# A decoder layer's FFN down-projection, turned round: activations stationary, weights moving

## Chip, core and metric

One NeuronCore of one Trainium2 chip runs the whole layer in one launch. The metric is the device time of that launch in microseconds (us). Five engines work from queues of their own and meet through semaphores: TensorE (PE), VectorE (DVE), ScalarE (ACT), GpSimd (POOL) and SyncE (SP, which here only starts DMAs).

## What is computed

A hybrid decoder layer on 256 tokens with model width 2048: an input projection, latent attention beside a gated recurrence, a merge, cross-attention to 256 memory rows, and a convolutional FFN of width 5632. The change touches only the FFN and the end:

```python
h = rmsnorm(x, g_pre_ffn[l])
up = causal_dwconv(h @ w_up[l], w_fconv[l], b_fconv[l])
gate, val = jnp.split(up, 2, axis=-1)
x = x + rmsnorm((jax.nn.gelu(gate, approximate=True) * val) @ w_down[l], g_post_ffn[l])
```

`rmsnorm(x, g)` is x / sqrt(mean(x*x) + 1e-6) * g over the 2048 features of a token. All is float32.

## The kernel before

**Layout.** Activations live feature-major: a "feature tile" has 128 features on the partitions and 256 tokens along the free axis. `hsp` and `asp` hold 16 such tiles each, split in two parts that add up to the float32 value: the first 256 columns are the high part (rounded to fp32r), the last 256 the low part.

**Weights.** They stream through a ring of four slots of up to 2048 columns: SP loads a piece into `raw`, ACT writes its high part to `wsp` (`hi`, line 822), DVE the low part (`lo`, line 1176), and PE multiplies. `piece` (line 286) loads into a slot as soon as the piece that was four earlier has its low part. `hi` for the pieces c = 2 and 3 of a round waits for `gemm_step` of everything before the round (line 819); for c = 4 and 5 (the first two of the next round) it waits for c = 0 and 1 of this round (line 817). So a round's first two pieces are split during the round before, its last two after it has begun.

**One product.** `feature_tile` (line 406) takes a 128x128 block of a weight as the stationary operand and issues two matmuls per block: the high weights over [x high | x low], 512 columns, and the low weights over x high alone, 256 columns. Three of the four partial products are so formed in 768 columns. ACT copies the cross half of the bank (`cross`, line 824) and DVE adds it to the other half (`add`, line 1179). `token_tile` (line 419) does the same with the operands exchanged, in the key/value up-projection and one cross-attention product.

**FFN.** `GROUPS` (line 43) cuts the 44 tiles of the hidden width into 16, 16 and 12. For each group an up phase makes hidden tiles two at a time into `asp` (conv, gelu, product on POOL, split into high and low), then a down phase (`dn_round`, PE line 779) forms the 16 output tiles of that group, four per round, one bank and one piece each; a piece holds 128 output columns of all the group's hidden rows. The results are summed over the groups in `big_a`. The first down round does 2 tiles up to the group's last two hidden tiles before it waits for those (lines 782 to 787).

**The first up round** of group 0 ends with `norm(4 * KT)` on PE (line 656): it sums the squares of x over partitions with a matmul against ones, into bank 4, for the scale of the norm before the FFN. POOL adds up those squares (line 1724). DVE's `rms(7, ...)` (lines 1207 to 1212) then turns the sum into a scale, `rms_ready` 7; `UR` is multiplied by it.

**The end.** POOL squares and adds the 16 result tiles (lines 1704, 1707) as they come; after the last PE sums over partitions (`norm(5 * KT)`), DVE computes the scale on 128x256 elements (lines 1197 to 1201), DVE and POOL multiply (1614, 1730), DVE applies the gain and adds x in `big_b` (1618), PE transposes 32 blocks (798), ACT copies eight banks (1162) and SP stores four times 512 KB (380).

## Time and profile before

| | us |
|---|---|
| three runs, median (lowest, highest) | 1876.27 (1875.63, 1879.04) |
| profiled execution, first to last instruction | 1877.5 |
| PE busy in it | 1798.7 (96%) |
| DVE busy | 1215.4 (65%) |
| ACT busy | 973.1 (52%) |
| POOL busy | 334.2 (18%) |
| mean DMA rate | 172 GB/s |

The page gives no time of the profiled execution but its span. The span is 1.2 us above the median of the runs and inside their spread. An engine is "busy" in this table while an instruction of its own is in it; matmuls overlap each other in the records, so the distance between two starts, not a record's length, says what one costs. "PEclk" is the granted TensorE clock as a share of 2.4 GHz.

### The profile page before, as it was taken

The numbers are of one execution on the slowest core, as the hardware profiler recorded it, in microseconds if no ns is written. First come the engines' busy times: TensorE is split into PE (matmuls) and PEld (weight loads), VectorE is DVE, ScalarE is ACT, GpSimd is POOL, SyncE is SP. The second block draws the span as 40 slices with busy tenths as digits, with TensorE's granted clock in tenths as the row PEclk, the third lists the DMA queues.
The fourth block names the chain that finished last, engine by engine and source line by source line (L and its number), as shares of the span: only waits on it lengthen the run. The fifth ranks groups of instructions, "written<-read, shape, count | busy, mean of one in ns | idle before, by whom it ended". The sixth has DMA issues, their size and how long they took to land.

```text
span 1877.5 us, 29213 instructions
## 1 busy us (share of the span) xinstructions
PE 1798.7 (96%) x10026; PEld 1547.0 (82%) x10026; DVE 1215.4 (65%) x1508; ACT 973.1 (52%) x1265; POOL 334.2 (18%) x375
## 2 busy tenths in 40 slices
PE   6999999999999999999998779999999999999995
PEld 5788888888888888888887558888888888888884
DVE  5666665455688874447465568776457776567776
ACT  5555555453577664445345545555345554345552
POOL 0001110000244431112243360010000000000074
PEclk9999999999999999999999879999999999999997
DMA  6544445656555565666645225657645667656561
GB/s 216 185 134 135 134 157 175 206 174 195 157 190 183 179 197 189 195 192 209 198 147 168 91 68 179 200 179 185 196 157 187 194 185 199 195 171 194 162 169 45
DMA packets 344230, 322.50 MB, mean 172 GB/s; under 512 B 5792, under 2 KB 334196, under 8 KB 343412
## 3 DMA queue, kind: packets, MB, share of 16 engines
q1 hardware_dynamic: 339124, 314.51, 53.7%
q10 hardware_dynamic: 5056, 7.34, 1.1%
q8 instruction: 29, 0.48, 0.1%
q14 instruction: 21, 0.17, 0.0%
HBM read 319.73 MB, written 2.10 MB: 171 GB/s over the span
## 4 chain that ended last, share of the span: by engine, by line
PE 86%; DVE 6%; ACT 3%; issue 2%; POOL 2%; DMA 0%; ACTq 0%; DVEq 0%; POOLq 0%
PE ps L414 80%; ACT wsp L822 2%; DVE wsp L1176 2%; POOL scr L1724 2%; PE ps L430 1%; PE ps L571 1%; PE ps L570 1%; PE ps L619 1%; DVE hsp L1472 1%; PE ps L477 1%; DVE big_b L1466 1%; DVE big_b L1618 0%; DVE scr L1197 0%; DMA big_a<-in_x 0%; PE ps L584 0%
## 5 line engine op out<-in xcount | busy, mean ns | idle before, releaser
L414 PE MATMUL ps<-hsp,wsp 128*128 128x512 f32 (+1 forms) x6432 | 1157.2, 341 | 19.7 <-DVE wsp L1176 8.6
L414 PEld LDWEIGHTS ps<-hsp,wsp 128*128 128x128 f32 x6432 | 992.1, 189 | 175.0 <-issue 14.0
L1176 DVE TENSOR_TENSOR wsp<-raw,wsp 128x2048 fp32r<-128x2048 f32 (+2 forms) x312 | 707.7, 2287 | 232.9 <-ACT wsp L822 230.1
L822 ACT ACTIVATE wsp<-raw 128x2048 fp32r<-128x2048 f32 (+2 forms) x312 | 580.5, 1884 | 13.8 <-PE ps L414 10.2
L414 PE MATMUL ps<-asp,wsp 128*128 128x512 f32 (+1 forms) x2816 | 505.5, 341 | 9.0 <-DVE scr L1295 4.4
L414 PEld LDWEIGHTS ps<-asp,wsp 128*128 128x128 f32 x2816 | 435.8, 190 | 75.9 <-DVE scr L1295 4.7
L833 ACT ACTIVATE cr<-ps 128x256 f32<-128x256 f32 x337 | 126.7, 381 | 546.2 <-PE ps L414 525.0
L1758 POOL TENSOR_TENSOR scr<-scr 128x256 f32<-128x256 f32 x44 | 34.2, 797 | 630.0 <-DVE scr L1556 630.0
L1184 DVE TENSOR_TENSOR cr<-ps,cr 128x256 f32<-128x256 f32 x140 | 56.9, 420 | 105.3 <-ACT cr L833 104.6
L1110 ACT ACTIVATE scr<-scr,par 128x256 f32<-128x256 f32 x88 | 48.2, 595 | 63.3 <-DVE scr L1545 63.3
L1678 POOL TENSOR_TENSOR scr<-scr 128x256 f32<-128x256 f32 x16 | 28.6, 1787 | 256.7 <-ACT scr L968 256.7
L1184 DVE TENSOR_TENSOR scr<-ps,cr 128x256 f32<-128x256 f32 x76 | 30.1, 417 | 59.9 <-ACT cr L833 59.8
L1550 DVE SCALAR_TENSOR_TENSOR scr<-scr,par 128x255 f32<-128x255 f32 x88 | 42.6, 484 | 27.5 <-ACT scr L1110 27.2
L1724 POOL TENSOR_TENSOR scr<-scr 128x256 f32<-128x256 f32 x48 | 46.6, 970 | 75.6 <-ACT scr L1031 40.0
L1184 DVE TENSOR_TENSOR big_a<-ps,cr 128x256 f32 (+1 forms) x64 | 25.7, 420 | 50.2 <-ACT cr L833 50.1
L897 ACT ACTIVATE scr<-scr,st 128x128 f32<-128x128 f32 (+1 forms) x32 | 14.3, 448 | 69.2 <-DVE st L1323 69.2
L430 PE MATMUL ps<-wsp,asp 128*128 128x512 f32 (+1 forms) x256 | 47.7, 342 | 0.0
L1143 ACT ACTIVATE asp<-scr 128x256 f32 (+1 forms) x44 | 18.4, 418 | 53.2 <-POOL scr L1758 53.2
L430 PEld LDWEIGHTS ps<-wsp,asp 128*128 128x128 f32 x256 | 40.1, 190 | 5.8
L1707 POOL TENSOR_TENSOR scr<-scr 128x256 f32<-128x256 f32 x32 | 42.4, 1324 | 3.8 <-POOL scr L1704 2.5
L1584 DVE TENSOR_TENSOR asp<-scr,asp 128x256 f32 (+1 forms) x44 | 18.9, 429 | 35.9 <-ACT asp L1143 35.9
L1556 DVE SCALAR_TENSOR_TENSOR scr<-scr,par 128x254 f32<-128x254 f32 x88 | 38.3, 477 | 0.0
(180 smaller groups left out, 944.8 us busy)
## 6 DMA issues: line engine op xcount, KB each, us to landing
raw<-in_w_up SPq DMA_DIRECT2D x88, 1024.0 KB, 5.2
raw<-in_w_in SPq DMA_DIRECT2D x64, 1024.0 KB, 5.3
raw<-in_w_down SPq DMA_DIRECT2D x32, 1024.0 KB, 6.1
raw<-in_w_in SPq DMA_DIRECT2D x32, 768.0 KB, 4.2
raw<-in_w_o_mla SPq DMA_DIRECT2D x16, 1024.0 KB, 6.0
raw<-in_w_o_lru SPq DMA_DIRECT2D x16, 1024.0 KB, 5.6
raw<-in_w_out SPq DMA_DIRECT2D x16, 1024.0 KB, 5.5
raw<-in_w_down SPq DMA_DIRECT2D x16, 768.0 KB, 5.1
```

The lines of the kernel that those rows point to most:

```text
L414: mm = pe.matmul(ps[:, bank, 0:w], lhs(part, k), x[:, 0:w], start=(f and part == 0), stop=(l and n == 1))
L430: mm = pe.matmul(o, x, r, start=(f and part == 0), stop=(l and n == 1))
L822: act.activation(wsp[:, p0 % SLOTS, 0, 0:n], raw[:, p0 % SLOTS, 0:n], ACT.Copy).then_inc(hi_done, 1)
L833: act.activation(cr[:, slot, :], ps[:, bank, T:2 * T], ACT.Copy).then_inc(cross_done, 1)
L1110: act.activation(UC[2 * v + e], UR[2 * v + e], ACT.Identity, scale=col(W_F + 2 * P, m), bias=col(B_F, m)).then_inc(up_bias, 1)
L1176: dve.tensor_tensor(wsp[:, slot, 1, 0:n], raw[:, slot, 0:n], wsp[:, slot, 0, 0:n].bitcast(F32), ALU.subtract).then_inc(lo_done, 1)
L1184: return dve.tensor_tensor(dst, ps[:, bank, 0:T], cr[:, slot, :], ALU.add)
L1550: own.mark(dve.scalar_tensor_tensor(out=buf[:, 1:T], in0=src[:, 0:T - 1], scalar=col(W_F + P, m), in1=buf[:, 1:T], op0=ALU.mult, op1=ALU.add))
L1556: dve.scalar_tensor_tensor(out=buf[:, 2:T], in0=src[:, 0:T - 2], scalar=col(W_F, m), in1=buf[:, 2:T], op0=ALU.mult, op1=ALU.add).then_inc( ...
L1707: pool.tensor_tensor(ACC, ACC, ACS[e], ALU.add).then_inc(ysq_done, 1)
L1724: pool.tensor_tensor(ACC, ACC, ACS[n % 2], ALU.add).then_inc(ysq_done, 1)
L1758: pool.tensor_tensor(HID[e], UC[e], UC[2 + e], ALU.mult).then_inc(hid_out, 1)
```

## The change

The down phases and the end of the kernel are rewritten.

- A piece of `w_down` is now one row tile: 128 hidden rows by all 2048 output columns. The last group has 12 pieces instead of 16.
- The stationary operand is a 128x128 block of `asp` (128 hidden features by 128 tokens), the moving one 512 columns of the weight. `TERMS` lists three matmuls of 512 columns for each of 2 token halves (m) and 4 column blocks (b): weight high with x high, weight low with x high, weight high with x low. All eight PSUM banks accumulate over the whole group. `cross` and `add` are gone from the down phases; DVE moves or adds each bank once per group (`dn_y`).
- All but the last four k run in order of k. In groups 0 and 1 the last four run m by m, waiting for each piece; in the last group they run bank by bank, after one wait for the fourth piece.
- x is turned token-major in round 1 of the first up phase (`turn_x3`: 32 transposes on PE into banks 4 to 7; `x3_copy`: eight copies on ACT). PE waits ahead of that round for `rms_ready` 7, since bank 4 held the sum of the norm.
- At the end ACT squares and sums along the free axis, DVE multiplies by a row of gains (a 1 MB broadcast load, once the last piece is split), computes the scale on one column per token half and adds x, and SP stores eight times 256 KB. POOL, the norm matmul, the transposes and the copies are gone from the end.

```diff
+TERMS = [(0, 0), (1, 0), (0, 1)]
...
     PH_UP.append(Phase(_last, _count // 2, [0, 2, 0, 2]))
-    PH_DN.append(Phase(PH_UP[-1], KT // 4, [1] * 4))
+    PH_DN.append(Phase(PH_UP[-1], _count // 4, [0] * 4))
...
+        x3_tok, y_tok = a_tok, b_tok
+        g_row, sq_junk = raw[:, 2, :], raw[:, 3, :]
+        yg = scr[:, :].rearrange("p (m d) -> p m d", m=2)
...
-                def dn_cols(i):
+                def dn_rows(i):
                     for c in range(4):
-                        piece(dn, i, c, fn, P, w_dn[:, f0:f0 + fn, bass.ds(i * 512 + c * P, P)])
-                rounds(sp, dn, dn_cols)
-            for kq in range(4):
-                sp.wait_ge(fin_copied, 2 * kq + 2)
-                cols = slice(kq * 512, (kq + 1) * 512)
-                sp.dma_start(out_tok[:, :, cols], out_sb[:, :, cols]).then_inc(out_stored, 16)
-            sp.wait_ge(out_stored, 64)
+                        piece(dn, i, c, 1, D, w_dn[:, bass.ds(i * 4 + f0 + c, 1), :])
+                rounds(sp, dn, dn_rows)
+            sp.wait_ge(lo_done, PIECES)
+            sp.dma_start(g_row, a["g_post_ffn"].to_broadcast([P, D])).then_inc(g_in, 16)
+            for m in range(2):
+                for b in range(4):
+                    sp.wait_ge(fin_out, 4 * m + b + 1)
+                    cols = slice(b * 512, (b + 1) * 512)
+                    sp.dma_start(out_tok[:, m, cols], out_sb[:, m, cols]).then_inc(out_stored, 16)
+            sp.wait_ge(out_stored, 128)
...
-                def up_round(i, first=False):
+                if n:
+                    pe.wait_ge(y_out, 8 * n - 4)
+                def turn_x3(kq):
+                    for m in range(2):
+                        if kq >= 2:
+                            pe.wait_ge(x3_copied, 2 * kq - 4 + m + 1)
+                        for k in range(4 * kq, 4 * kq + 4):
+                            mm = pe.transpose(ps[:, 4 + (2 * kq + m) % 4, (k % 4) * P:(k % 4 + 1) * P],
+                                              big_b[:, k, m * P:(m + 1) * P], ident[:, :])
+                        mm.then_inc(x3_turned, 1)
+                def up_round(i, first=False, second=False):
                     def x2_sum(c):
                         if c == 3:
                             norm(4 * KT)
-                    wide_unit(up, i, 0, hsp, ready=x2_ready if first else None)
-                    wide_unit(up, i, 1, hsp, between=x2_sum if first else None)
+                    if second:
+                        pe.wait_ge(res_out, 2 * KT)
+                        pe.wait_ge(rms_ready, 7)
+                    wide_unit(up, i, 0, hsp, between=turn_x3 if second else None, ready=x2_ready if first else None)
+                    wide_unit(up, i, 1, hsp, between=turn_x3 if second else x2_sum if first else None)
                 if n == 0:
-                    up_round(0, True)
-                    with pe.Fori(1, up.trips) as i:
+                    up_round(0, first=True)
+                    up_round(1, second=True)
+                    with pe.Fori(2, up.trips) as i:
                         up_round(i)
                 else:
                     rounds(pe, up, up_round)
-                enter(dn, [0, 1, 2, 3])
-                def dn_part(i, c, ks):
+                def dn_mm(c, k, m, b, first, last):
+                    for t, (part, low) in enumerate(TERMS):
+                        x = asp[:, k, low * T + m * P:low * T + (m + 1) * P]
+                        mm = pe.matmul(ps[:, 4 * m + b, :], x, wsp[:, c, part, b * 512:(b + 1) * 512],
+                                       start=(first and t == 0), stop=(last and t == 2))
+                    return mm
+                pe.wait_ge(y_out, 8 * n)
+                for k in range(fn - 4):
+                    i, c = k // 4, k % 4
                     arrive(dn, i, c)
...
-                    if isinstance(i, int):
...
-                rounds(pe, dn, dn_round, first_apart=True)
-            norm(5 * KT)
...
-                pe.wait_ge(res_out, 2 * KT + 4 * kq + 4)
...
+                    pe.wait_ge(hid_lo, f0 + k + 1)
+                    for m in (1, 0):
+                        if k == 0 and m == 0:
+                            pe.wait_ge(tile_out, up.t_end)
+                        for b in range(4):
+                            mm = dn_mm(c, k, m, b, k == 0, False)
+                    mm.then_inc(gemm_step, 1)
+                i, last_ks = dn.trips - 1, range(fn - 4, fn)
+                if n < len(GROUPS) - 1:
+                    for m in range(2):
+                        for c, k in enumerate(last_ks):
+                            arrive(dn, i, c)
+                            pe.wait_ge(hid_lo, f0 + k + 1)
+                            for b in range(4):
+                                mm = dn_mm(c, k, m, b, False, c == 3)
+                                if c == 3 and (b < 3 or m == 0):
+                                    mm.then_inc(dn_done, 1)
+                            if m == 1:
+                                mm.then_inc(gemm_step, 1)
+                else:
+                    arrive(dn, i, 3)
+                    pe.wait_ge(hid_lo, f0 + fn)
+                    for m in range(2):
+                        for b in range(4):
+                            for c, k in enumerate(last_ks):
+                                mm = dn_mm(c, k, m, b, False, c == 3)
+                            mm.then_inc(dn_done, 1)
...
+                def x3_copy(quarters):
+                    act.wait_ge(res_out, 2 * KT)
+                    for kq in quarters:
+                        for m in range(2):
+                            act.wait_ge(x3_turned, 2 * kq + m + 1)
+                            act.activation(x3_tok[:, m, kq * 512:(kq + 1) * 512], ps[:, 4 + (2 * kq + m) % 4, :],
+                                           ACT.Copy).then_inc(x3_copied, 1)
...
+                    if split:
+                        x3_copy(range(2))
                     if not first:
                         hi(up, i, 5)
                         pair(1)
...
                                        ACT.Copy).then_inc(hid_hi, 1)
+                    if split:
+                        x3_copy(range(2, 4))
...
                 def dn_round(i):
                     for c in range(4):
                         hi(dn, i, c + LEAD)
-                        cross(dn, i, c)
                 rounds(act, dn, dn_round, last_apart=(n == len(GROUPS) - 1))
-            root(8, RS, RV)
-            for kq in range(4):
-                for m in range(2):
-                    act.wait_ge(fin_turned, 2 * kq + m + 1)
-                    act.activation(out_sb[:, m, kq * 512:(kq + 1) * 512], ps[:, 2 * kq + m, :], ACT.Copy).then_inc(fin_copied, 1)
+            act.wait_ge(lo_done, PIECES)
+            for m in range(2):
+                for b in range(4):
+                    act.wait_ge(y_out, 8 * (len(GROUPS) - 1) + 4 * m + b + 1)
+                    act.activation(sq_junk[:, b * 512:(b + 1) * 512], y_tok[:, m, b * 512:(b + 1) * 512], ACT.Square,
+                                   accum_out=st[:, 40 + 4 * m + b:41 + 4 * m + b]).then_inc(fin_sq, 1)
+                root(8 + m, st[:, 4 + m:5 + m], st[:, 2 + m:3 + m])
...
+                def dn_y(m, b):
+                    if n < len(GROUPS) - 1 and (m, b) == (1, 3):
+                        dve.wait_ge(gemm_step, dn.g_end)
+                    else:
+                        dve.wait_ge(dn_done, 7 * n + 4 * m + b + 1)
+                    y, src = y_tok[:, m, b * 512:(b + 1) * 512], ps[:, 4 * m + b, :]
+                    if n == 0:
+                        dve.tensor_copy(y, src).then_inc(y_out, 1)
+                    else:
+                        dve.tensor_tensor(y, y, src, ALU.add).then_inc(y_out, 1)
+                with dve.Fori(0, dn.trips - 1) as i:
                     for c in range(4):
                         lo(dn, i, c + LEAD)
...
-                        y = tile_at(big_a, i * 4 + c)
...
-            rms(8, norm_sum, 5, 4, D)
...
+                lo(dn, dn.trips - 1, 2)
+                lo(dn, dn.trips - 1, 3)
+                if n < len(GROUPS) - 1:
+                    for b in range(4):
+                        dn_y(0, b)
+                    lo(dn, dn.trips - 1, 4)
+                    lo(dn, dn.trips - 1, 5)
+                    for b in range(4):
+                        dn_y(1, b)
+            def gain(m, b):
+                cols = slice(b * 512, (b + 1) * 512)
+                dve.wait_ge(y_out, 8 * (len(GROUPS) - 1) + 4 * m + b + 1)
+                own.mark(dve.tensor_tensor(yg[:, m, cols], y_tok[:, m, cols], g_row[:, cols], ALU.mult))
+            def fin_rms(m):
+                v, root_, r0, r = (st[:, at + m:at + m + 1] for at in (2, 4, 6, 26))
+                dve.wait_ge(fin_sq, 4 * m + 4)
+                own.link(dve.tensor_reduce(st[:, 48 + m:49 + m], st[:, 40 + 4 * m:44 + 4 * m], AX, ALU.add))
+                dve.tensor_scalar(v, st[:, 48 + m:49 + m], 1.0 / D, EPS, ALU.mult, ALU.add).then_inc(var_ready, 1)
+                dve.wait_ge(root_ready, 8 + m)
+                newton(v, root_, r0, r)
+            def fin(m, b):
+                cols = slice(b * 512, (b + 1) * 512)
+                dve.scalar_tensor_tensor(out=out_sb[:, m, cols], in0=yg[:, m, cols], scalar=st[:, 26 + m:27 + m],
+                                         in1=x3_tok[:, m, cols], op0=ALU.mult, op1=ALU.add).then_inc(fin_out, 1)
+            dve.wait_ge(lo_done, PIECES)
+            dve.wait_ge(x3_copied, 8)
+            for b in range(4):
+                dn_y(0, b)
+            dve.wait_ge(g_in, 16)
+            for b in range(4):
+                gain(0, b)
+            fin_rms(0)
+            own.wait()
+            for b in range(4):
+                dn_y(1, b)
+                fin(0, b)
+                gain(1, b)
+            fin_rms(1)
+            own.wait()
+            for b in range(4):
+                fin(1, b)
...
-            own.link(pool.memset(ACC, 0.0))
...
-                    add_square(dn.t(i, j), y, i * 4 + 4 * KT + j, j % 2)
...
-            own.n, own.off = n3 + 4 * dn.trips, 0
-            scale_tiles(big_a, 8, range(1, KT, 2))
```

## Rows read from the trace of the kernel before

**Rows 1.** The page: busy time and its share of the span, by engine
```profile
PE 1798.7 (96%) x10026; PEld 1547.0 (82%) x10026; DVE 1215.4 (65%) x1508; ACT 973.1 (52%) x1265; POOL 334.2 (18%) x375
```

**Rows 2.** Timeline of PE, FFN to end: start us, us, instructions [idle before <-releaser]
```profile
1121.45 1.22 PE L656 MATMUL ps<-scr,ones 128*128 128x256 f32 x2 [6.54 <-POOL scr L1724]
1122.11 24.56 PE L414 MATMUL ps<-hsp,wsp 128*128 128x512 f32 x128
1148.38 11.53 PE L414 MATMUL ps<-hsp,wsp 128*128 128x512 f32 x64 [1.72 <-DVE wsp L1176]
1160.10 124.03 PE L414 MATMUL ps<-hsp,wsp 128*128 128x512 f32 x704 [0.18 <-DVE wsp L1176]
1283.97 90.60 PE L414 MATMUL ps<-asp,wsp 128*128 128x512 f32 x512
1374.41 180.32 PE L414 MATMUL ps<-hsp,wsp 128*128 128x512 f32 x1024
...
1780.13 8.63 PE L414 MATMUL ps<-asp,wsp 128*128 128x512 f32 x48
1790.46 59.19 PE L414 MATMUL ps<-asp,wsp 128*128 128x512 f32 x336 [1.71 <-DVE wsp L1176]
1852.73 1.22 PE L656 MATMUL ps<-scr,ones 128*128 128x256 f32 x2 [3.08 <-POOL scr L1707]
```

**Rows 3.** Timeline of PE in windows of 0.01 us inside the first down phase
```profile
1300.68 0.63 PE L414 MATMUL ps<-asp,wsp 128*128 128x512 f32 x2
1300.91 0.51 PE L414 MATMUL ps<-asp,wsp 128*128 128x512 f32 x2
1301.15 0.51 PE L414 MATMUL ps<-asp,wsp 128*128 128x256 f32 x2
```

**Rows 4.** Timeline of PE at 84 us: both operand orders next to each other
```profile
83.75 2.99 PE L414 MATMUL ps<-asp,wsp 128*128 128x512 f32 x16
86.58 2.99 PE L430 MATMUL ps<-wsp,asp 128*128 128x512 f32 x16
```

**Rows 5.** Chain of waits, 16 transposes between matmuls: start us, us, what
```profile
861.25 1.75 PE ps L477 x16
```

**Rows 6.** Timeline of DVE: the last step of the seventh scale
```profile
1129.29 0.43 DVE L1201 TENSOR_TENSOR scr<-scr 128x256 f32<-128x256 f32 x1
```

**Rows 7.** Timeline of PE and one-us windows: restarts after idle time (PEclk after the bracket)
```profile
75.42 5.48 PE L414 MATMUL ps<-asp,wsp 128*128 128x512 f32 x16 [4.39 <-DVE scr L1295]
81.00:82.00 1.00, 1.00 (x7) 0.88 0.88 340
1125.00:1126.00 1.00, 1.00 (x6) 0.64 0.01 2
```

**Rows 8.** Timeline of ACT and DVE at two starts of a phase or round
```profile
1151.24 0.75 DVE L1545 TENSOR_TENSOR scr<-cr,scr 128x256 f32<-128x256 f32 x2
1155.42 0.42 ACT L1143 ACTIVATE asp<-scr 128x256 fp32r<-128x256 f32 x1 [0.28 <-POOL scr L1758]
1780.89 0.42 DVE L1184 TENSOR_TENSOR cr<-ps,cr 128x256 f32<-128x256 f32 x1 [1.55 <-ACT cr L833]
1786.17 1.92 ACT L822 ACTIVATE wsp<-raw 128x2048 fp32r<-128x2048 f32 x1
1788.11 2.29 DVE L1176 TENSOR_TENSOR wsp<-raw,wsp 128x2048 fp32r<-128x2048 f32 x1 [1.23 <-ACT wsp L822]
```

**Rows 9.** Groups of instructions by shape: busy us, mean ns of one
```profile
L1333 DVE TENSOR_TENSOR asp<-ps,asp 128x512 f32 x7 | 4.8, 680 | 0.0
L1197 DVE RECIPROCAL st<-st 128x2 f32<-128x2 f32 x2 | 0.3, 166 | 3.0 <-ACT st L809 3.0
L809 ACT ACTIVATE st<-st 128x2 f32<-128x2 f32 x2 | 0.4, 204 | 0.0
```

**Rows 10.** Chain of waits, two of its last pieces
```profile
1869.84 0.88 DVE big_b L1618 x2
...
1873.18 1.14 ACT raw L1162 x2
```

More of the change, by code:

```diff
@@ L765, in _ @@
                     rounds(pe, up, up_round)
-                enter(dn, [0, 1, 2, 3])
-                def dn_part(i, c, ks):
-                    arrive(dn, i, c)
-                    if ks[0] == 0:
-                        claim(dn, i, c)
-                    for k in ks:
-                        wv = [wsp[:, c, part, 0:fn * P].rearrange("p (k c) -> p k c", k=fn) for part in range(2)]
-                        feature_tile(dn, i, c, c, c, c, lambda part, _, k=k: wv[part][:, k, :], k, 1, asp, k == 0,
-                                     k == fn - 1, k == fn - 1)
@@ L779, in dn_round @@
-                def dn_round(i):
-                    if isinstance(i, int):
-                        pe.wait_ge(hid_lo, f0 + fn - 2)
-                        for c in range(2):
-                            dn_part(i, c, range(fn - 2))
-                        pe.wait_ge(hid_lo, f0 + fn)
-                        for c in range(2):
-                            dn_part(i, c, range(fn - 2, fn))
-                    for c in range(2 if isinstance(i, int) else 0, 4):
-                        dn_part(i, c, range(fn))
@@ L790, in _ @@
-                rounds(pe, dn, dn_round, first_apart=True)
-            norm(5 * KT)
-            for kq in range(4):
-                pe.wait_ge(res_out, 2 * KT + 4 * kq + 4)
-                for m in range(2):
-                    for k in range(4 * kq, 4 * kq + 4):
-                        mm = pe.transpose(ps[:, 2 * kq + m, (k % 4) * P:(k % 4 + 1) * P],
-                                          big_b[:, k, m * P:(m + 1) * P], ident[:, :])
-                    mm.then_inc(fin_turned, 1)
+                def dn_mm(c, k, m, b, first, last):
[4 more added lines that the diff above has]
+                    return mm
@@ L1599, in dn_round @@
+                with dve.Fori(0, dn.trips - 1) as i:
                     for c in range(4):
                         lo(dn, i, c + LEAD)
-                        y = tile_at(big_a, i * 4 + c)
-                        if n == 0:
-                            add(dn, i, c, y).then_inc(tile_out, 1)
-                        else:
-                            own.link(add(dn, i, c, cr[:, c, :]))
-                            dve.tensor_tensor(y, y, cr[:, c, :], ALU.add).then_inc(tile_out, 1)
-                rounds(dve, dn, dn_round, last_apart=(n == len(GROUPS) - 1))
@@ L1608, in _ @@
-                if n:
-                    own.n = n0d + 4 * dn.trips
-                own.off = 0
-            rms(8, norm_sum, 5, 4, D)
-            for k in range(0, KT, 2):
-                own.link(dve.tensor_tensor(big_a[:, k, :], big_a[:, k, :], RR, ALU.mult))
-                for j in (k, k + 1):
-                    if j % 2:
-                        dve.wait_ge(y_scaled, 2 * KT + j // 2 + 1)
-                    dve.scalar_tensor_tensor(out=big_b[:, j, :], in0=big_a[:, j, :], scalar=par[:, G_POST_FFN + j:G_POST_FFN + j + 1],
-                                             in1=big_b[:, j, :], op0=ALU.mult, op1=ALU.add).then_inc(res_out, 1)
+                lo(dn, dn.trips - 1, 2)
@@ L1759, in _ @@
                 rounds(pool, up, up_round, first_apart=(f0 == 0))
-            own.link(pool.memset(ACC, 0.0))
-            n3, dn = own.n, PH_DN[-1]
-            def dn_round(i):
-                own.n, own.off = n3, i * 4
-                for j in range(4):
-                    y = big_a[:, bass.ds(i * 4 + j, 1), :].rearrange("p a t -> p (a t)")
-                    add_square(dn.t(i, j), y, i * 4 + 4 * KT + j, j % 2)
-            rounds(pool, dn, dn_round)
-            own.n, own.off = n3 + 4 * dn.trips, 0
-            scale_tiles(big_a, 8, range(1, KT, 2))
 NAMES = ["x", "mem", "positions", "g_pre_mix", "g_post_mix", "w_in", "g_ckv", "w_ukv", "w_o_mla", "w_conv_lru",
```

9 lines of the change are left out of this document (3 added, 6 removed).

## Prediction

> **What bounds the kernel now.** I began with busy time: PE 96% of the span, no other engine over 65% [rows 1]. So the first question is PE's: how many columns it streams, and where it stands still. The second view was PE's timeline over the FFN [rows 2]. The reader should see long unbroken blocks, where splits, adds and loads are all hidden, and a few gaps in brackets: 6.54 us ahead of a norm, 1.72 and 0.18 us in the next rounds, 1.71 us in the last down phase, and the stretch behind the last matmul, which ends at 1790.46 + 59.19 = 1849.65 while the span ends at 1877.5: 27.8 us of tail. Third, I read single starts, to know what a matmul costs; fourth, PE's restarts after idle time. An edit counts here only if it changes PE's stream, one of its gaps, or the tail.
>
> **The stream (D).** Before, a block of weights costs 512 + 256 columns, 704 blocks: 540,672 columns. After, 44 k x 2 halves x 4 column blocks x 3 terms = 1056 matmuls of 512: also 540,672. The question is the price of a 512. A full down phase takes 1374.41 - 1283.97 = 90.44 us for 512 matmuls, 0.353 us a pair, and the last one 8.63 + 59.19 = 67.8 us for 384 [rows 2]; together 248.7. If cost goes by columns, a 512 takes 2/3 of 0.353 = 0.2355 us: 248.7 again. Two 512s in a row start 0.23 and 0.24 us apart (1300.68, 1300.91, 1301.15) [rows 3], and exchanging operands changes nothing: a block of 16 in the old order runs from 83.75 to 86.58, 2.83 us, and the block in the new order has the same 2.99 us record [rows 4]. Bounds for 1056: 0.234 and 0.237 us, 247.1 to 250.2. I take 0, with -1.6 and +1.5 as ends.
>
> Those rows show 0.235 us for a 512 at the full clock. The Trainium skill, page "TensorE: Matmul & The Clock Gate", section "Back-to-back issue gap", gives N/2.4 + 2.5 ns, 216 ns; by it 1056 x 0.216 would be 228, some 20 us less. The rows speak against it, even where two 512s adjoin.
>
> **Other work of the down phases.** Gone are 48 crosses on ACT, 48 adds and 32 sums on DVE; they lay beside PE's stream and bring nothing. Twelve pieces instead of 16 in the last group save splits, also hidden. Each piece still feeds PE 24 x 0.2355 = 5.65 us against 1.92 us of ACT and 2.29 us of DVE [rows 8], and still is 1 MB. At the start of a phase two things are new. PE needs banks 0 to 3 after 12 matmuls, 2.8 us in; up's last add ended at 1780.89 + 0.42, 1.2 us in [rows 2, 8]. The third piece is ready 1788.11 + 2.29 - 1780.13 = 10.3 us in; the last group now wants it at 11.3 us (before, at 8.6, hence the 1.71 us). That gap goes. Between groups the last four k run half by half, so a slot comes free 2.8 us into the second half; high and low part take 4.3 us more, ready at 7.1 of 11.3 us. The dn_y of the first half hide under the second half. No cost; without that cover each would be 0.7 us.
>
> **The turn of x, and its wait (A).** 32 transposes: 16 take 1.75 us inside a stream [rows 5], so 3.5 us, now on a PE that has no slack. ACT's eight copies are discussed below. The wait is dearer. Before round 1 PE now waits for the seventh scale, ready at 1129.29 + 0.43 = 1129.7 [rows 6], where it used to begin at 1122.1 [rows 2]. Nothing of PE's is in between and everything queued behind it stands: 7.6 us. Nor does DVE or ACT need round 1 for that scale. What is late next? The old gaps of 1.72 and 0.18 us were waits for splits, which now have time: 1.9 us given back, if the splits are not late again. Reckon from the end T of round 1's matmuls. PE turns the last 8 blocks (0.9) and does two pieces (11.3), so wants piece three at T + 12.2. Crosses and adds end at T + 0.9; from UR's first scaling to the end of the hidden high parts took 1155.42 + 0.42 - 1151.24 = 4.6 us [rows 8]; four copies of a bank 2.3 us (1.14 for two [rows 10]); high part 1.92, low part 2.29: T + 12.1 or so with latencies. Just in time. I take the whole 1.9 as given back.
>
> The clock: restarting after idle gaps, PE stayed at half speed (1.2 GHz) to the 81 us window after a restart at 75.42 (5.7 us), and into the 1125 window after one at 1121.45 (4.2 us) [rows 2, 7]. Half the cold time is lost: 2.8 and 2.1 us. Here 2.1 us was lost already; I add 0.4 (ends -0.7 and +1). A = 7.6 + 3.5 - 1.9 + 0.4 = +9.6, ends +8 and +11.5.
>
> **The last four k (B).** In the last group PE asks for the fourth piece before it starts the last round. That piece's high part (line 819) may start only when all earlier rounds are done, and behind that of the third: 1.92 + 2.29 + 2.29 with hand-overs = 6.7 us of standing still, with nothing else queued for PE. (In groups 0 and 1 the same piece is wanted 8.5 us into the round, so is covered.) The gap is as long as the 6.54 us one and longer than the 4.39 us one, after which the clock had fallen [rows 2, 7]: + 2.5 us (2.1 to 2.8). Less the old 1.7: B = +7.5, ends +6.5 and +8.5.
>
> **The tail (C).** From the last matmul: dn_y 0.7 after a small backlog (I get 0.0 to 0.3), the fused add of another block 0.75, gain 0.65, so DVE is at 2.1; the square on ACT, about as long as a bank's copy, 0.6, ends sooner. Then reduce and scale, 2 x 0.2; root 0.2 + hand-over; five one-column steps of 0.166 with 0.03 each [rows 9], 1.0; now 3.8. Four final adds: a 512 from PSUM is 0.680 [rows 9], a fused 256 0.44 in a pair [rows 10]; about 0.65 each at pitch, 6.4. Before, from the end of the last copy (1873.18 + 1.14 = 1874.32 [rows 10]) to the span's end there were 3.2 us for 512 KB; for half the bytes I take 0.6 us less (an estimate; ends 0 and 1.6): 9.0. The first half's root, table load and adds lie under the second half's 11.3 us; without that cover they would cost some 4 us by the same steps (1.6 for the scale, 2.6 for four adds). C = 9.0 - 27.8 = -18.8, ends -19.5 and -17.
>
> **Sum.** 0 + 9.6 + 7.5 - 18.8 = -1.7 us. The parts are differences within the profiled execution (span 1877.5, 1.2 above the median), so I put them on the median: 1876.3 - 1.7 = 1874.6. With the ends of A to D taken together, this case alone runs from 1871 to 1879.
>
> **Rivals.**
> - *Slower: the splits of round 2 come late.* The margin at T + 12.2 is nil. Should the first four copies also sit on the path (because ACT reaches the last crosses late), piece three comes 2 to 3 us late. With both cold restarts at the 2.8 end, +1, and the stream at +1.5, the time is near 1880.5. It decides as soon as the high part of the third piece starts later than 9.7 us after T. For it: today that very spot has a gap. Against: DVE is free of the fifth piece's split by then. Chance 0.18.
> - *Faster: the 7.6 us wait is absorbed.* If the rounds behind it were held by splits or loads, PE would catch up: 1867. For it: two such gaps follow. Against: they come to 1.9 us only, and the block after 1160.10 is unbroken. Chance 0.12.
> - *Faster: a pure stream of 512s runs at 0.216 us.* For it: 25% fewer matmuls and weight loads, and a stream of 512s alone does not occur in this trace. Against: the adjoining 512s. 1874.6 - 20 = 1854. Chance 0.07. The page above is its only source of a number for that pace; by the rows' lower end, 0.23 us, it would be 1869.
> - *The change doesn't do what it says* in the down phases: one of the covers named above (banks at the start of a phase, slots between groups) fails in each of the three groups, and PE stands 2 us there each time, 1880.6. Chance 0.03.
>
> **How the numbers follow.** The forecast case has 0.60. A measurement of this kernel can tell some 0.2%, 3.75 us, from no change: faster is below 1872.5, slower above 1880.0. Faster: 0.19 of the rivals and 0.12 of the forecast case, 0.31. Slower: most of the first rival, the last one, and 0.02, 0.19. Same: 0.50. The range leaves out the 0.216 pace and the far end of the stalls: 1865 to 1882.
>
> **What would show it.** A: PE's first idle time in round 1 of the first up phase is about 7 us behind DVE's last scale step, with 16 transposes in each unit; no gap ahead of piece three of round 2. B: one idle time of 6.7 us that ends about 25 us ahead of the last matmul's end (22.6 and the clock), ended by DVE's low part. C: 9 us from last matmul to the end. D: a full down phase of 90.4 us. Down phases of 83 us, an unbroken start of round 1, or a gap after T + 12 would make the number wrong.

## The result, and the profile after

The changed kernel takes 1864.68 us (median of 4 runs, 1863.9 to 1867.45) against 1877.65 for the kernel before (4 runs, 1875.63 to 1879.46): a ratio of 0.993, 95% interval 0.9916 to 0.9944. That is 13 us less; 1.7 less had been forecast, and the range began at 1865. By the forecast's own line of 1872.5 us it is "faster", which had a chance of 0.31.

The page of the changed kernel: busy time, share of the span and count, by engine.

```profile
span 1862.1 us, 27993 instructions
...
PE 1782.3 (96%) x9672; PEld 1523.9 (82%) x9672; DVE 1181.3 (63%) x1448; ACT 956.0 (51%) x1230; POOL 278.5 (15%) x334
```

PE has 354 matmuls fewer and 16.4 us less busy time, though it streams as many columns [rows 1]. The timeline of PE over the FFN shows where (start us, us, instructions, idle time before them). L423 is `feature_tile`, L797 the new down matmul, L768 the turn of x.

```profile
1118.43 1.22 PE L665 MATMUL ps<-scr,ones 128*128 128x256 f32 x2 [6.53 <-POOL scr L1805]
1126.80 7.16 PE L423 MATMUL ps<-hsp,wsp 128*128 128x512 f32 x32 [7.15 <-issue]
1133.79 1.04 PE L768 MATMUL ps<-ident,big_b 128*128 128x128 f32 x8
1134.59 5.81 PE L423 MATMUL ps<-hsp,wsp 128*128 128x512 f32 x32
...
1154.05 135.21 PE L423 MATMUL ps<-hsp,wsp 128*128 128x512 f32 x768
1289.09 87.21 PE L797 MATMUL ps<-wsp,asp 128*128 128x512 f32 x384
1376.13 180.32 PE L423 MATMUL ps<-hsp,wsp 128*128 128x512 f32 x1024
1556.29 87.21 PE L797 MATMUL ps<-wsp,asp 128*128 128x512 f32 x384
...
1778.45 43.69 PE L797 MATMUL ps<-wsp,asp 128*128 128x512 f32 x192
1828.66 24.06 PE L797 MATMUL ps<-wsp,asp 128*128 128x512 f32 x96 [6.53 <-DVE wsp L1220]
```

Beside [rows 2] the reader sees: the norm at 1118.43 stood at 1121.45 before, so 3.0 us of the 15.4 between the two spans lie ahead of everything that was changed. That start moves from run to run: in the edited versions of the changed kernel below that leave all earlier code alone it lies between 1118.02 and 1121.13. Then a new gap of 7.15 us ahead of round 1; no gap in round 2; full down phases of 1376.13 - 1289.09 = 87.04 us for 384 matmuls, 0.2267 us each, where 512 took 90.44 us; up phases between them unchanged (180.16 both times); a gap of 6.53 us ahead of the last 96 matmuls; and 1862.1 - 1852.72 = 9.4 us behind the last one, where there were 27.8. The 7.15 us carry no releaser in the view, but they end 0.1 us behind the last step of the seventh scale on DVE:

```profile
1126.27 0.43 DVE L1245 TENSOR_TENSOR scr<-scr 128x256 f32<-128x256 f32 x1
```

The balance from stage to stage, each from those starts:

| stage | before | after | change | forecast |
|---|---|---|---|---|
| A: from the norm to the first down matmul | 162.52 | 170.66 | +8.1 | +9.6 |
| D: down matmuls at full pace (90.44 x 2 + 67.8; 1056 x 0.2267) | 248.7 | 239.4 | -9.3 | 0 |
| B: standing and cold time in the last down phase | 1.7 | 74.27 - 65.3 = 9.0 | +7.3 | +7.5 |
| C: tail | 27.85 | 9.4 | -18.4 | -18.8 |
| sum | | | -12.3 | -1.7 |

With the 3.0 us ahead of the change that is the difference of the spans, 15.4. One term is wrong, D. Single starts of the new stream (timeline of PE, windows of 0.01 us around 1300) are a steady 0.22 or 0.23 us apart, whatever term of the three it is:

```profile
1300.43 0.39 PE L797 MATMUL ps<-wsp,asp 128*128 128x512 f32 x1
1300.65 0.39 PE L797 MATMUL ps<-wsp,asp 128*128 128x512 f32 x1
1300.88 0.39 PE L797 MATMUL ps<-wsp,asp 128*128 128x512 f32 x1
1301.11 0.39 PE L797 MATMUL ps<-wsp,asp 128*128 128x512 f32 x1
```

### The profile page after: what moved, and what is told of

Read it like the earlier page. It is cut to its first block, busy times and chain, and to the rows that moved or that the text cites. A ratio compares the mean times of both kernels' runs of the same rounds, so it can differ in the third digit from the quotient of the medians.

```text
span 1862.1 us, 27993 instructions
## 1 busy us (share of the span) xinstructions
PE 1782.3 (96%) x9672; PEld 1523.9 (82%) x9672; DVE 1181.3 (63%) x1448; ACT 956.0 (51%) x1230; POOL 278.5 (15%) x334
## 4 chain that ended last, share of the span: by engine, by line
PE 88%; DVE 5%; ACT 2%; issue 2%; POOL 2%; SPq 0%; DMA 0%; DVEq 0%; ACTq 0%; POOLq 0%
PE ps L423 69%; PE ps L797 13%; POOL scr L1805 2%; ACT wsp L852 2%; DVE wsp L1220 1%; PE ps L439 1%; PE ps L580 1%; PE ps L579 1%; PE ps L628 1%; DVE hsp L1516 1%; DVE big_b L1510 1%; DMA raw<-in_w_in 0%; PE ps L718 0%; SPq L339 0%; PE ps L593 0%
## 5 line engine op out<-in xcount | busy, mean ns | idle before, releaser
L423 PE MATMUL ps<-hsp,wsp 128*128 128x512 f32 (+1 forms) x6432 | 1157.2, 341 | 25.6 <-DVE hsp L1516 8.1
L423 PEld LDWEIGHTS ps<-hsp,wsp 128*128 128x128 f32 x6432 | 991.6, 189 | 181.1 <-issue 20.2
L1220 DVE TENSOR_TENSOR wsp<-raw,wsp 128x2048 fp32r<-128x2048 f32 (+2 forms) x308 | 695.1, 2281 | 293.8 <-ACT wsp L852 291.0
L852 ACT ACTIVATE wsp<-raw 128x2048 fp32r<-128x2048 f32 (+2 forms) x308 | 571.5, 1884 | 138.7 <-PE ps L797 125.3
L863 ACT ACTIVATE cr<-ps 128x256 f32<-128x256 f32 x289 | 108.8, 382 | 418.5 <-PE ps L423 397.6
L423 PE MATMUL ps<-asp,wsp 128*128 128x512 f32 (+1 forms) x1408 | 253.9, 341 | 7.3 <-DVE scr L1339 4.4
L423 PEld LDWEIGHTS ps<-asp,wsp 128*128 128x128 f32 x1408 | 218.0, 189 | 40.8 <-DVE scr L1339 4.7
L797 PE MATMUL ps<-wsp,asp 128*128 128x512 f32 x1056 | 242.2, 391 | 6.5 <-DVE wsp L1220 6.5
L797 PEld LDWEIGHTS ps<-wsp,asp 128*128 128x128 f32 x1056 | 199.6, 189 | 48.5 <-DVE wsp L1220 6.9
L1839 POOL TENSOR_TENSOR scr<-scr 128x256 f32<-128x256 f32 x44 | 34.2, 796 | 631.4 <-DVE scr L1600 631.4
L1228 DVE TENSOR_TENSOR cr<-ps,cr 128x256 f32<-128x256 f32 x108 | 43.6, 420 | 80.6 <-ACT cr L863 80.5
L1759 POOL TENSOR_TENSOR scr<-scr 128x256 f32<-128x256 f32 x16 | 28.6, 1786 | 255.0 <-ACT scr L998 255.0
L1805 POOL TENSOR_TENSOR scr<-scr 128x256 f32<-128x256 f32 x48 | 46.6, 970 | 75.6 <-ACT scr L1061 40.0
L1184 ACT ACTIVATE asp<-scr 128x256 f32 (+1 forms) x44 | 18.5, 420 | 53.1 <-POOL scr L1839 53.1
L439 PEld LDWEIGHTS ps<-wsp,asp 128*128 128x128 f32 x256 | 39.8, 188 | 5.8
```

The lines of the kernel that those rows point to most:

```text
L423: mm = pe.matmul(ps[:, bank, 0:w], lhs(part, k), x[:, 0:w], start=(f and part == 0), stop=(l and n == 1))
L439: mm = pe.matmul(o, x, r, start=(f and part == 0), stop=(l and n == 1))
L797: mm = pe.matmul(ps[:, 4 * m + b, :], x, wsp[:, c, part, b * 512:(b + 1) * 512], start=(first and t == 0), stop=(last and t == 2))
L852: act.activation(wsp[:, p0 % SLOTS, 0, 0:n], raw[:, p0 % SLOTS, 0:n], ACT.Copy).then_inc(hi_done, 1)
L863: act.activation(cr[:, slot, :], ps[:, bank, T:2 * T], ACT.Copy).then_inc(cross_done, 1)
L1220: dve.tensor_tensor(wsp[:, slot, 1, 0:n], raw[:, slot, 0:n], wsp[:, slot, 0, 0:n].bitcast(F32), ALU.subtract).then_inc(lo_done, 1)
```

## Experiments on the pace

A "512" or "256" is a matmul with that many moving columns, a "pair" is one of each. Code cuts are marked with three dots. Six of these versions (all here but e_oldruns) were run once each; their paces are read inside the down phases, where the granted clock was 1.00 in each of them.

Why does a 512 take 0.2267 us, when 2/3 of the old pair was 0.2355? Three candidates: the exchanged operands (O), the stationary block that now often repeats (S), or the width itself, the 256 having cost more than its columns (W).

**e_wide.** The old order of operands, all matmuls 512 wide.

```diff
-                        w = T if part else 2 * T
+                        w = T if part and not both else 2 * T
...
-                                     k == fn - 1, k == fn - 1)
+                                     k == fn - 1, k == fn - 1, both=True)
```

> The kernel before, with one edit: in the down phases the low weights are multiplied with both parts of x, so both matmuls of a block are 512 columns wide (the result only gains the smallest of the four partial products). Theory W (width: a 512 costs 0.2267 us in any orientation, and it is the 256 that costs more than half of it): a full down phase of 512 matmuls takes 512 x 0.2267 = 116 us. Theory O (orientation: the old order of operands costs 0.2355 us per 512): 120.6 us. The kernel before took 90.4 us there.

A full down phase takes 1399.26 - 1283.20 = 116.06 us, 0.2267 us each, to the digit what the new order has. The time was 1947.78 us against 1878.87: a third more columns in the down phases. PE's timeline of e_wide, the first down phase and what follows:

```profile
1283.20 116.22 PE L414 MATMUL ps<-asp,wsp 128*128 128x512 f32 x512
1399.26 180.32 PE L414 MATMUL ps<-hsp,wsp 128*128 128x512 f32 x1024
```

O falls: with all matmuls 512 wide, the weight as the moving operand is no faster than as the stationary one.

**e_alt.** No two neighbours share the stationary block.

```diff
+                        for b in range(4):
+                            for part, low in TERMS:
+                                for m in (1, 0):
+                                    mm = pe.matmul(ps[:, 4 * m + b, :], asp[:, k, low * T + m * P:low * T + (m + 1) * P],
+                                                   wsp[:, c, part, b * 512:(b + 1) * 512], start=False, stop=False)
```

> The changed kernel with the matmuls of the k loop (k from 1 to the fifth from last) reordered so that no two neighbours have the same stationary block: for each column block and term first one token half, then the other. Theory S (a repeated stationary block makes the pure stream cheap): a full down phase goes from 87.0 toward 90 us. Theory W: 87.0 us, unchanged.

The 264 reordered matmuls of a phase take 1358.40 - 1298.56 = 59.84 us, again 0.2267 each. S falls, for 512s; nothing here tests it for narrower ones. (The time was 1868.67 us. In this run the norm began 2.7 us later than in the changed kernel's, and the piece behind the new wait lost 1.4 us more to the clock.) PE's timeline of e_alt:

```profile
1298.56 60.00 PE L809 MATMUL ps<-wsp,asp 128*128 128x512 f32 x264
1358.40 21.92 PE L797 MATMUL ps<-wsp,asp 128*128 128x512 f32 x96
```

**e_mix.** The new order of operands with the old mix of widths.

```diff
-                        mm = pe.matmul(ps[:, 4 * m + b, :], x, wsp[:, c, part, b * 512:(b + 1) * 512],
-                                       start=(first and t == 0), stop=(last and t == 2))
+                        for h in range(2 if part else 1):
+                            n = T if part else 2 * T
+                            mm = pe.matmul(ps[:, 4 * m + b, h * n:(h + 1) * n], x,
+                                           wsp[:, c, part, b * 512 + h * n:b * 512 + (h + 1) * n],
+                                           start=(first and t == 0), stop=(last and t == 2))
```

> The changed kernel, only the low-weight term cut into two of 256 columns; a full down phase has 256 matmuls of 512 and 256 of 256 columns, as many pairs as the kernel before. Theory W: 256 x 0.353 = 90.4 us, as before the change. Theory O: 87 us.

1380.35 - 1291.18 = 89.17 us, between the two theories: widths cost 2.1 of the 3.4 us, but a pair here is 0.348 us, not 0.353. The time was 1871.27 us. Here the sequence is 512, 512, 256, 256; before, the widths alternated. That made the next pair of theories. PE's timeline of e_mix:

```profile
1291.18 89.34 PE L799 MATMUL ps<-wsp,asp 128*128 128x512 f32 x512
1380.35 180.32 PE L423 MATMUL ps<-hsp,wsp 128*128 128x512 f32 x1024
```

**e_group.** The kernel before, its 512s and 256s grouped by twos.

```diff
-                    for k in ks:
...
+                    for k in ks[::2]:
+                        l = k + 1 == fn - 1
+                        for part in (1, 0) if l else (0, 1):
+                            for kk in (k, k + 1):
+                                w = T if part else 2 * T
+                                mm = pe.matmul(ps[:, c, 0:w], wv[part][:, kk, :], asp[:, kk, 0:w],
...
```

> The kernel before, in the down phases the matmuls of two neighbouring k put together: two of 512 columns, then two of 256, in the old order of operands. Theory N (neighbours: alternating 512 and 256 costs more than two of a kind in a row): a full down phase of 512 matmuls falls from 90.4 to 89.2 us, what the changed kernel's order of operands took with the same sequence of widths. Theory O' (the rest of the difference is the orientation): it stays at 90.4 us.

1373.95 - 1284.50 = 89.45 us, 1.0 less than 90.44: theory N, nearly whole. Changes of width cost. PE's timeline of e_group:

```profile
1284.50 89.61 PE L780 MATMUL ps<-asp,wsp 128*128 128x512 f32 x512
1373.95 180.24 PE L414 MATMUL ps<-hsp,wsp 128*128 128x512 f32 x1024
```

The time of this run, 1879.44 us, shows nothing of that gain (before: 1878.48). Its gaps in the first up phase and in the last down phase were 2.03 and 1.82 us long, and behind each the granted clock was 0.50 for 2 to 3 us; the kernel before has 1.72 and 1.71 us there, and 1.00 behind them.

**e_256 and e_128.** What a narrow matmul costs by itself. `PARTS` is 2 in e_256 and 4 in e_128. (An earlier version, e_halves, cut every matmul in two; it has no measured time.)

```diff
+PARTS = 2
...
+                        parts = 1 if first or last else PARTS
+                        w = 512 // parts
+                        for h in range(parts):
+                            mm = pe.matmul(ps[:, 4 * m + b, h * w:(h + 1) * w], x,
+                                           wsp[:, c, part, b * 512 + h * w:b * 512 + (h + 1) * w],
...
```

> The changed kernel with each matmul of 512 columns cut into two of 256 with the same stationary block (but for the first and the last k of a group). Of a full phase's 384 matmuls 336 become 672 of 256. If each matmul costs columns / 2.4 GHz and a fixed 0.013 us, a 256 takes 0.120 and the phase 48 x 0.2267 + 672 x 0.120 = 91.5 us; if it takes the 0.1265 that the old pair leaves for it, 95.9; if columns alone decide, 87.

> The same with four matmuls of 128 columns (same exceptions). A fixed 0.013 us a matmul makes a 128 0.067 us: 10.9 + 1344 x 0.067 = 101 us a full phase. If a matmul can't be shorter than the load of the next stationary block (the transposes of 128 columns came every 0.10 to 0.11 us), 1344 x 0.105 + 10.9 = 152 us.

PE's timeline of e_256, the first down phase and the phase behind it:

```profile
1288.97 91.73 PE L801 MATMUL ps<-wsp,asp 128*128 128x512 f32 x720
1380.54 180.32 PE L424 MATMUL ps<-hsp,wsp 128*128 128x512 f32 x1024
```

A phase takes 91.57 us: (91.57 - 48 x 0.2267) / 672 = 0.1201 us for a 256 (the time was 1875.18 us). The 256 columns between a 512 and a 256 cost 0.1066 us, 2.40 columns a ns: the full clock. A 512 is 0.2133 + 0.0134, a 256 is 0.1067 + 0.0134: columns at 2.4 GHz and a fixed 0.013 us.

With 128 columns the phase takes 1452.98 - 1291.90 = 161.08 us, 0.1117 us each, not the 0.067 of that rule, and the time was 2099.11 us. Each matmul has a weight load of its own in the trace, though four in a row share the block. The Trainium skill, page "TensorE: Matmul & The Clock Gate", section "LDWEIGHTS (loading the stationary operand)", puts a load of 128 columns at 107 ns; the distance between two starts here, 0.112 us, is within 5 ns of that. That the load sets this floor is likely but not shown: no run changes the load alone. The same page, section "Back-to-back issue gap", has the formula by which a 512 takes 216 ns; that is 11 ns short of 0.2267 us here. PE's timeline of e_128:

```profile
1291.90 161.25 PE L801 MATMUL ps<-wsp,asp 128*128 128x512 f32 x1392
1452.98 180.32 PE L424 MATMUL ps<-hsp,wsp 128*128 128x512 f32 x1024
```

So by that rule the old pair should have cost 0.2267 + 0.1201 = 0.3468 us, and it took 0.3532.

**e_oldruns.** The kernel before, all 512s of a piece first, then its 256s, in every phase that allows it.

```diff
-                for k in range(kn):
...
-                    parts = [1, 0] if l and not f else [0, 1]
...
+                order = [(0, k) for k in range(kn - 1)] + [(1, k) for k in range(kn)] + [(0, kn - 1)]
...
+                for n, (part, k) in enumerate(order):
...
```

> The kernel before with its operands as they were; only the order of matmuls inside a piece changes, in all phases that use the feature tile with no readiness wait: all 512s of a piece's accumulation, then all its 256s (the last 512 last), where 512 and 256 alternated. If it is the alternation of widths that costs 6 ns a pair over (512 + 256) / 2.4 GHz + 2 x 0.013 us, a full down phase falls from 90.4 to near 88.9 us, an up phase of 1024 matmuls from 180.2 to near 178, and the time by 15 to 27 us, to about 1857. If e_group's 1 us was only the pairing of equal neighbours by two, and longer rows of 256s cost load time: down phase 89.4 or above, 1866.

1867.55 us against 1877.73, ratio 0.9948 (0.9932 to 0.9965): 10 us from nothing but the order of the same matmuls. A full down phase takes 89.08 us and the second up phase 178.77 instead of 180.16. The cost of alternation is real, but I had over-rated it, for the up phases above all: 1.4 us of a down phase against 1.5 expected, and 1.4 of an up phase against 2.2. By the time alone the second figure, 1866, was the nearer. The first up phase gained nothing: from the norm to the first down matmul it took 162.65 us, against 162.52. Its gap is 2.01 us long, and behind it the granted clock was down to 0.50, as a window of three us shows (PEclk is the first of the last three numbers; DMA share and GB/s follow). PE's timeline of e_oldruns, and that window:

```profile
1115.05 1.22 PE L662 MATMUL ps<-scr,ones 128*128 128x256 f32 x2 [5.05 <-POOL scr L1729]
1141.99 135.88 PE L413 MATMUL ps<-hsp,wsp 128*128 128x512 f32 x768 [2.01 <-DVE wsp L1181]
1277.70 89.24 PE L413 MATMUL ps<-asp,wsp 128*128 128x512 f32 x512
1366.78 178.94 PE L413 MATMUL ps<-hsp,wsp 128*128 128x512 f32 x1024
1545.55 89.23 PE L413 MATMUL ps<-asp,wsp 128*128 128x512 f32 x512
```

```profile
1143.00:1146.00 3.00, 3.00 (x12) 0.50 0.94 312
```

**Where the alternation's cost sits.** The trace has the start of each matmul in ns. The mean distance from a matmul's start to the next one, in the first down phase:

| run | widths | a 512, ns | a 256, ns |
|---|---|---|---|
| before | 512 and 256 in turn | 236.1 | 117.2 |
| e_mix | by twos | 233.2 | 115.2 |
| e_group | by twos | 232.6 | 116.8 |
| e_oldruns | runs of up to 16 | 228.5 | 119.5 |
| changed kernel | 512 only | 226.7 | |
| e_256 | its 672 of 256 | | 120.0 |

So the surplus sits on the 512s, while the 256s among them are a little cheaper than alone. And it isn't a matter of the next neighbour: in e_oldruns the first five 512s behind a run of 256s take 233, 235, 228, 233 and 231 ns, and from the sixth on 227; in the kernel before, the few 512s that adjoin (two by two) take 236 and 233 ns. Three single starts of e_oldruns show it, the first, sixth and eleventh 512 of a run: five take 1.17 us, the next five 1.13.

```profile
1299.74 0.63 PE L413 MATMUL ps<-asp,wsp 128*128 128x512 f32 x2
...
1300.91 0.39 PE L413 MATMUL ps<-asp,wsp 128*128 128x512 f32 x1
...
1302.04 0.62 PE L413 MATMUL ps<-asp,wsp 128*128 128x512 f32 x2
```

The 3.4 us of a full down phase are then: 128 matmuls fewer x 0.0134 = 1.7, and the rest, 256 pairs x 0.0065 = 1.7, for the alternation. That second figure is what the rule leaves over; e_oldruns, whose runs still change width, wins back 1.4 of it by order alone. Over all down phases that is 352 x 0.0134 + 704 x 0.0065 = 4.7 + 4.6 = 9.3 us, the whole of D.

## Experiments on the two waits

**e_last.** The last round takes its first half piece by piece.

```diff
-                    arrive(dn, i, 3)
...
+                    for c, k in enumerate(last_ks):
+                        arrive(dn, i, c)
...
+                        for b in range(4):
+                            mm = dn_mm(c, k, 0, b, False, c == 3)
...
+                    for b in range(4):
+                        for c, k in enumerate(last_ks):
+                            mm = dn_mm(c, k, 1, b, False, c == 3)
+                        mm.then_inc(dn_done, 1)
```

> The changed kernel; the last round of the last group runs its first token half piece by piece, waiting for each, and only its second half bank by bank. My accounting: the 6.5 us of idle time and the 2.2 us that the half clock costs behind it go, and the tail stays 9.4 us: 8.7 us less, about 1856. Rival (the banks of the first half now come all at once, so DVE is late behind the last matmul): the tail grows by 2 us or more, 1858 or above.

1858.1 us, ratio to the kernel before 0.9896 (0.9879 to 0.9912), against 0.993 for the changed kernel: some 6 us. In the trace the last down phase falls from 74.27 to 65.44 us, 8.8 of the 9.0, and the tail is 1855.7 - 1846.15 = 9.55: no lateness of DVE. The 2 us or so that the median lacks lie outside: this profile began its last down phase at 1780.71 rather than 1778.45, 0.8 of it because the restart in round 1 lost more to the clock (7.80 us for 32 matmuls, 6.99 in the changed kernel). PE's timeline of e_last, its last row:

```profile
1780.71 65.44 PE L797 MATMUL ps<-wsp,asp 128*128 128x512 f32 x288
```

**e_wait.** The wait for the seventh scale stands behind the first piece.

```diff
                 def turn_x3(kq):
+                    if kq == 0:
+                        pe.wait_ge(res_out, 2 * KT)
+                        pe.wait_ge(rms_ready, 7)
...
-                    if second:
-                        pe.wait_ge(res_out, 2 * KT)
-                        pe.wait_ge(rms_ready, 7)
```

> The changed kernel with the wait for the seventh scale moved from ahead of round 1 to ahead of the first transposes, behind its first piece. My accounting: the 7.15 us of idle time shrink to about 0; but then ACT's four copies of x and the splits of round 2 are too late by about 3 us (third piece wanted at 1158, its low part ready at 1161 on the clock of the changed kernel's trace), so 4 us net, about 1860.5. Rival (the wait is absorbed later): no more than 1 us gained, about 1864.

1864.9 us, ratio 0.993 (0.9913 to 0.9947): nothing, and my accounting was wrong. PE's timeline, rounds 1 and 2:

```profile
1119.86 7.45 PE L423 MATMUL ps<-hsp,wsp 128*128 128x512 f32 x32
1127.62 1.06 PE L771 MATMUL ps<-ident,big_b 128*128 128x128 f32 x8 [0.30 <-DVE scr L1245]
...
1144.81 1.97 PE L771 MATMUL ps<-ident,big_b 128*128 128x128 f32 x8 [4.03 <-ACT big_a L1140]
1146.43 7.66 PE L423 MATMUL ps<-hsp,wsp 128*128 128x512 f32 x32
```

And ACT's, same columns; L1184 is the last high part of round 0's hidden tiles, L1140 are the first four copies of x:

```profile
1138.86 0.42 ACT L1184 ACTIVATE asp<-scr 128x256 fp32r<-128x256 f32 x1 [0.28 <-POOL scr L1839]
...
1144.18 2.03 ACT L1140 ACTIVATE big_a<-ps 128x512 f32<-128x512 f32 x4
```

The 7.15 us shrank to 0.30, but the third quarter of the turn needs a bank that ACT must have copied, and ACT comes to its copies at 1144.18: it has round 0's chain before it, which ends 20.1 us behind the start of the norm here and in the changed kernel alike, and then its part of round 1's first two tiles. PE waits 4.03 us there, the granted clock falls to 0.50 once more, and the next 32 matmuls take 7.66 us where 5.65 is usual. From the norm to the first down matmul it is 170.59 us, against 170.66. I had asked what PE would wait for in round 2 and not what its own transposes would wait for.

**e_best.** Both edits, and the second four copies one round later.

> Both edits together, and the second four copies of x on ACT moved into round 2 behind the split of its fifth piece's successor, so that they no longer stand ahead of the splits of its third and fourth piece. My accounting: 8.7 us from the last round, 7 us from the wait: about 1849. If the copies were not what made round 2 late, 1852.

1856.37 us, ratio 0.9886 (0.9869 to 0.9902), where 1849 or 1852 was expected. The 4.03 us gap stood unchanged in front of the third quarter, so this is e_last and little more; the copies that I moved weren't those that PE waits for.

```profile
1143.63 1.97 PE L771 MATMUL ps<-ident,big_b 128*128 128x128 f32 x8 [4.03 <-ACT big_a L1144]
```

**e_turn.** The turn spread over rounds 1 and 3, the copies over rounds 2 and 4, with the last round of e_last.

```diff
-                    up_round(1, second=True)
+                    up_round(1, turns={2: 0, 3: 1})
+                    up_round(2)
+                    up_round(3, turns={0: 2, 1: 3})
```

> The changed kernel with the last round as in e_last and the turn of x spread: the wait for the seventh scale and the first two quarters of the transposes behind the third and fourth piece of round 1, the other two in round 3; ACT's copies in rounds 2 and 4, behind the split that is wanted last. My theory (the 7.15 us wait and then the 4 us wait for ACT's copies were both paid, and the splits leave slack of 1.9 us only): 5 to 7 us less than e_last, 1852. Rival (what bounds rounds 1 and 2 is ACT and DVE, whichever wait PE has): 1 to 2 us less than e_last, 1857.

1850.45 us, ratio 0.9856 (0.9837 to 0.9876), some 7.5 us under e_last: the rival falls, and the wait was a real price, once nothing took its place. (`turns={2: 0, 3: 1}` puts the first two quarters of the turn behind the third and fourth piece.) From the norm (1119.05) to the first down matmul (1283.22) it is 164.2 us, 7.2 less than in e_last and 1.7 over the kernel before: 3.2 for 32 transposes less the 1.5 us that they fill of the old split gap. PE's timeline of e_turn, with no gap ahead of round 1 and 0.16 us left in round 2:

```profile
1119.05 1.22 PE L665 MATMUL ps<-scr,ones 128*128 128x256 f32 x2 [6.54 <-POOL scr L1815]
1119.71 18.84 PE L423 MATMUL ps<-hsp,wsp 128*128 128x512 f32 x96
...
1157.63 17.21 PE L423 MATMUL ps<-hsp,wsp 128*128 128x512 f32 x96 [0.16 <-DVE wsp L1230]
...
1283.22 87.21 PE L802 MATMUL ps<-wsp,asp 128*128 128x512 f32 x384
```

**e_runs.** e_turn with the order of e_oldruns in the remaining feature tiles.

> e_turn with that same order of matmuls in the remaining feature tiles. By the alternation theory 3100 pairs at 4 to 6 ns: 12 to 20 us less than e_turn, about 1834; by the other about 1842.

1841.61 us, ratio 0.9807 (0.9791 to 0.9823), the fastest version: 9 us under e_turn. The alternation theory's 12 to 20 us did not come; the second figure, 1842, did, and for the same reason as in e_oldruns.

## Why the prediction was wrong

- **D, the stream: wrong, 0 against -9.3.** The step that failed is "If cost goes by columns, a 512 takes 2/3 of 0.353 = 0.2355 us", with the bounds of 0.234 and 0.237 us around it. Two terms were put at nothing: a fixed 0.0134 us a matmul, 4.7 us for 352 fewer (e_256), and 6.5 ns a pair for the alternation, 4.6 us (e_group, e_oldruns). The adjoining 512s in [rows 3] were read rightly, 0.236 and 0.234 us; what failed is the step from them to a stream of 512s alone, since behind 256s a 512 reaches its own pace of 0.227 only after five of its kind. A bound must come from outside the mix: 512 columns at 2.4 GHz, 0.213 us. The forecast's range would then have reached to 1851 (1056 x 0.2133 = 225.3, 23.4 less). The count of matmuls was in the text (25% fewer) and was given to a rival with 0.07. That rival named half of the cause, and its size (-20) was twice too large; the rows' 0.23 would have given -5.8, too little.
- **A, the turn and its wait: right in kind, 8.1 for 9.6, near the low end of +8.** The wait cost 7.7 in starts (8.37 from norm to piece against 0.66); the transposes 4 x 0.79 = 3.2, not 3.5; the old gaps of 1.9 went, and piece three of round 2 was in time. The clock cost less than before, where +0.4 was forecast: 32 matmuls took 6.99 us instead of 5.64, 1.35 lost against 2.0 (128 in 24.56 us, where 22.5 is the full pace). The other runs show that this term wanders: 7.1 to 8.4 us for the same piece.
- **B, the last four k: right, 7.3 for 7.5.** One gap of 6.53 us, forecast 6.7, ended by DVE's low part (e_last takes it away, and with it 8.8 us); then 24.06 us for 96 matmuls, some 2.2 over their 21.8. The windows of one us show the fall in that gap and the return (PEclk is the first of the last three numbers; DMA share and GB/s follow):

```profile
1826.00:1827.00 1.00, 0.00 (x0) 0.55 0.00 0
...
1832.00:1833.00 1.00, 1.00 (x4) 0.54 0.14 57
1833.00:1834.00 1.00, 1.00 (x6) 1.00 0.00 0
```

- **C, the tail: right, -18.4 for -18.8.** From the end of PE to the first of the last four adds 3.5 us (3.8 forecast), the adds 2.7, then 3.2 to the end; the smaller store saved nothing of the 0.6 I gave it (3.2 before too). The chain of waits in order of time:

```profile
1852.76 0.69 DVE big_b L1650
...
1856.21 0.75 DVE raw L1682
1856.96 0.66 DVEq L160
1857.62 1.32 DVE raw L1682 x2
```

- **The covers** held: PE's timeline has no gap at the start of a down phase or between groups, and none ahead of round 2, so the slower rivals did not come either.
- **The rival "the wait is absorbed"** was false as stated (the gap is there in full) and true in another way: e_wait shows that the wait lay over a chain on ACT that cost as much once the wait was gone; e_turn shows that both can be avoided.

## What to carry to other kernels

Price a matmul in the mix in which it will stand, by columns, by count and by changes of width, and keep the lower bound at columns over the full clock (here 0.213 us for a 512) until a stream of that kind has been seen. A wait on a busy engine is worth what is left when it is gone: ask next what the same engine's following instructions wait for. And where wide and narrow matmuls share the queue, try them in long runs: here that gave 0.5% of the kernel's time.

## What the runs showed that was not expected

- In a stream of one width a matmul costs its columns at 2.4 GHz and 0.0134 us more (512: 0.2267 us, 256: 0.1201), but with 128 columns and a weight load for each it takes 0.112 us, not 0.067.
- Alternating 512 and 256 columns costs 6.5 ns a pair over that sum in the down phases (0.3532 us against 0.3468), by twos 0.348 and 0.349, in runs of 16 0.348. In the up phases a pair took 0.3519, and 0.3492 in runs of 8. The surplus is on the 512s, and lasts for five of them behind a 256. Why is open.
- In streams of 512s, neither the orientation of the operands nor a repeated stationary block changes the price by 0.1 ns.
- Gaps of 1.71 and 1.72 us left the granted clock at 1.00, while behind gaps of 1.82, 2.01 and 2.03 us in other runs it was 0.50 for a few us. In e_oldruns that took back about what the first up phase had gained. What decides it is not shown.
